# A hybrid decoder step on eight cores: first attention with rows of tokens, a two-part first unit and paced page gathers

**Trace summary.** The page is one execution under the profiler, slowest core; times in us unless marked ns, Lnnn a source line. Parts: engine busy times, 40 slices in busy tenths (PEclk is TensorE's granted clock), DMA queues, the critical chain, the costliest instruction groups (busy, mean ns, idle before and its releaser), DMA issues.

```text
span 801.5 us, 12528 instructions; the slowest of 8 cores (777.4 to 801.5 us)
## 1 busy us (share of the span) xinstructions
PE 738.1 (92%) x5401; PEld 687.4 (86%) x5401; DVE 479.1 (60%) x643; ACT 324.2 (40%) x418; POOL 72.5 (9%) x92
## 2 busy tenths in 40 slices
PE   0696999989998999999999998999999899999996
PEld 0696989645897999999999998999997578899996
DVE  1853233569568667456465465655565633499995
ACT  2531001356253444244243342433442333577773
POOL 2353010250000000000000001010000000000000
PEclk9997999989999999999999999999999879999999
DMA  8545153441043556456657944764675724599970
GB/s 216 205 152 164 53 191 116 150 134 31 2 158 120 174 202 214 157 193 210 212 181 239 274 158 139 238 244 166 239 258 181 227 102 158 162 331 340 345 267 27
DMA packets 23303, 146.91 MB, mean 183 GB/s; under 512 B 3103, under 2 KB 3151, under 8 KB 9616
## 3 DMA queue, kind: packets, MB, share of 16 engines
q1 hardware_dynamic: 15984, 111.98, 41.9%
q0 software_dynamic: 7264, 34.13, 13.5%
HBM read 142.94 MB, written 14.07 MB: 196 GB/s over the span
## 4 chain that ended last, share of the span: by engine, by line
PE 80%; DVE 10%; DMA 5%; ACT 2%; issue 2%; SPq 0%; DVEq 0%; ACTq 0%
PE pp L634 67%; DMA raw<-in_wts 3%; DVE wlo L1010 3%; DMA xr<-in_xb 2%; DVE h_lo L1100 2%; PE pp L903 2%; PE pp L888 2%; PE pp L827 1%; PE pp L804 1%; PE pp L711 1%; DVE v L1359 1%; PE pp L897 1%; ACT whi L1499 1%; PE pp L801 1%; PE pp L814 1%
## 5 line engine op out<-in xcount | busy, mean ns | idle before, releaser
L1010 DVE TENSOR_TENSOR wlo<-raw,whi 128x2048 fp32r<-128x2048 f32 x104 | 237.9, 2289 | 92.2 <-ACT whi L1499 91.0
L1499 ACT ACTIVATE whi<-raw 128x2048 fp32r<-128x2048 f32 x104 | 198.0, 1914 | 212.1 <-DMA raw<-in_wts 206.4
L634 PE MATMUL pp<-whi,h_hi 128*128 128x256 f32 (+1 forms) x528 | 153.2, 290 | 27.1 <-DVE h_lo L1100 26.4
L634 PE MATMUL pp<-wlo,h_hi 128*128 128x256 f32 (+1 forms) x528 | 150.2, 285 | 6.1 <-issue 6.1
L634 PE MATMUL pp<-whi,h_lo 128*128 128x256 f32 (+1 forms) x528 | 149.8, 284 | 0.7 <-issue 0.4
L634 PE MATMUL pp<-h_hi,whi 128*128 128x332 f32 (+2 forms) x448 | 140.1, 313 | 5.8 <-DVE h_lo L1100 5.6
L634 PE MATMUL pp<-h_lo,whi 128*128 128x332 f32 (+2 forms) x448 | 137.5, 307 | 0.0
L634 PE MATMUL pp<-h_hi,wlo 128*128 128x332 f32 (+2 forms) x448 | 137.4, 307 | 0.0
L634 PEld LDWEIGHTS pp<-whi,h_hi 128*128 128x128 f32 (+1 forms) x528 | 100.5, 190 | 30.2 <-issue 24.7
L634 PEld LDWEIGHTS pp<-wlo,h_hi 128*128 128x128 f32 (+1 forms) x528 | 100.7, 191 | 6.5 <-issue 6.5
L634 PEld LDWEIGHTS pp<-whi,h_lo 128*128 128x128 f32 (+1 forms) x528 | 100.9, 191 | 0.0
(11 more groups left out here) (259 smaller groups left out, 1153.8 us busy)
## 6 DMA issues: line engine op xcount, KB each, us to landing
raw<-in_wts SPq DMA_DIRECT2D x104, 1024.0 KB, 6.4
out_o_d<-in_d POOLq DMA_DIRECT2D x15, 544.0 KB, 6.4
vpage<-in_cache_v POOLq DMA_DIRECT2D x1, 3328.0 KB, 24.0
poolm<-in_poolm POOLq DMA_DIRECT2D x4, 664.0 KB, 7.0
kpage<-in_cache_k POOLq DMA_DIRECT2D x1, 2048.0 KB, 16.9
out_o_d<-in_d POOLq DMA_DIRECT2D x4, 504.0 KB, 5.2
x<-in_xa SPq DMA_DIRECT2D x2, 664.0 KB, 14.0
kpage<-in_cache_k POOLq DMA_DIRECT2D x1, 1280.0 KB, 11.8
```

The costliest lines, as they stand in the source:

```text
L634: last = pe.matmul(out, l, r, start=(k == 0 and m == 0), stop=(k == KT - 1 and m == 2))
L1010: dve.tensor_tensor(wlo_v[slot_of(n)], kw(raw[slot_of(n)]), whi_v[n % NW].bitcast(F32), ALU.subtract).then_inc(wlo_ready, 1)
L1499: act.activation(whi[n % NW][:, :], raw[slot_of(n)][:, :], ACT.Copy).then_inc(whi_ready, 1)
```

**Starting point.**

| what | value |
|---|---|
| time, median of 3 runs (lowest, highest) | 805.4 us (802.79, 809.13) |
| the profiled execution's own time | 803.33 us |
| its span, core 0, the slowest | 801.5 us |
| spans of cores 0 to 3 | 801.5, 800.2, 799.4, 790.7 us |
| spans of cores 4 to 7 | 779.9, 787.0, 788.1, 777.4 us |
| granted TensorE clock, median of each die | 0.968 and 0.982 |
| busy, core 0: TensorE, VectorE, ScalarE, GpSimd | 738.1 (92%), 479.1 (60%), 324.2 (40%), 72.5 (9%) us |
| share of TensorE in the chain that ended last | 80% |

**Task.**

```python
def rmsnorm(x, g):
    xf = x.astype(jnp.float32)
    y = xf * lax.rsqrt(jnp.mean(xf * xf, axis=-1, keepdims=True) + RMS_EPS)
    return (y * g.astype(jnp.float32)).astype(x.dtype)
...
def diff_attn_core(q, ks, vs, masks, lam, lam_init, subln_g):
    B, Tq = q.shape[:2]
    logits = jnp.concatenate([jnp.einsum('bqhmd,bkhmd->bhmqk', q, k) for k in ks], axis=-1).astype(jnp.float32) * (HD_B ** -0.5)
    logits = jnp.where(jnp.concatenate(masks, axis=-1), logits, -jnp.inf)
    p = jax.nn.softmax(logits, axis=-1)
    a = p[:, :, 0] - lam * p[:, :, 1]
...
    o = rmsnorm(o, subln_g) * (1.0 - lam_init)
    return o.reshape(B, Tq, D_B)
...
def even_mixer(h, w_in, w_out, a_mix, a_scale, b_lam, b_subln_g, lam_init, pool_hist, pos0, kv_past):
    B, T, _ = h.shape
    proj = h @ w_in
    u = proj[..., :D_A]
    q = proj[..., D_A:D_A + D_B].reshape(B, T, H_B, 2, HD_B)
    k_flat = proj[..., D_A + D_B:D_A + 2 * D_B].reshape(B, T, H_B, 2 * HD_B)
    v = proj[..., D_A + 2 * D_B:].reshape(B, T, H_B, 2 * HD_B)
...
    y = jnp.concatenate([a_out, o_b], axis=-1) @ w_out
```

**Patch.** The mask of the first attention is added on VectorE, in the instruction that takes the maximum (of negated scores, so ScalarE's exponent has scale -1), and no longer on TensorE. Weights are no longer scaled by the first softmax's sum ahead of the product; the output is. The product has tokens on the partitions, so the head norm takes one sum of squares per token and head (ScalarE, with an accumulated output), scales the tiles, and TensorE turns them into features by tokens; the high and low halves are read from PSUM. The pooled halves of the output projection are placed between the turns. The first weight unit runs in two parts over the contraction (blocks 0 to 3 of all five jobs, then 4 to 7), with a fifth bank, is evacuated unscaled and scaled later. GpSimd's squares go to ScalarE, in four large instructions. The key pages are gathered one per finished job, and two pool matrices are loaded between them.

```diff
-        mask0 = [at("mask00", W_T, 2 * SEQ, F32R), at("mask01", W_QKV + 5968, SEQ, F32R)]
-        mask0r = [mask0[0][:, 0:SEQ], mask0[0][:, SEQ:2 * SEQ], mask0[1][:, :]]
+        mask0 = [at("mask00", W_T, 2 * SEQ), at("mask01", W_QKV + 5968, SEQ)]
+        masks0 = [mask0[0][:, 0:SEQ], mask0[0][:, SEQ:2 * SEQ], mask0[1][:, :]]
...
+        o_t = at("o_t", W_QKV + 6480, 12 * P)[:, :].rearrange("p (i f) -> p i f", i=12)
+        o_s, hsq_s, v_s = (at(n, W_O + 32 * i, 32) for i, n in enumerate(("o_s", "hsq_s", "v_s")))
+        squared_t = at("squared_t", W_O + 96, P)
+        ssq, rr = at("ssq", W_O + 224, 12), at("rr", W_O + 240, 12)
...
-            def low_half_squares():
-
-                pool.wait_ge(s_x[0], 32)
-                for src, c0, w in half(0):
-                    last = pool.tensor_tensor(sq[0][:, 0:4, c0:c0 + w], src[:, 0:4, 0:w], src[:, 0:4, 0:w], ALU.mult)
-                last.then_inc(n_low_half, 1)
-                pool.wait_ge(n_low_half, 1)
-                pool.tensor_tensor(sq[0][:, 0:2, :], sq[0][:, 0:2, :], sq[0][:, 2:4, :], ALU.add).then_inc(n_low_half, 1)
-                pool.wait_ge(n_low_half, 2)
-                pool.tensor_tensor(sq[0][:, 0, :], sq[0][:, 0, :], sq[0][:, 1, :], ALU.add).then_inc(n_low_half, 1)
...
-            low_half_squares()
             pool.wait_ge(job_done, 1)
             for g in range(2):
                 load(poolm[g], a["poolm"][:, 4 * N1 * g:4 * N1 * (g + 1)].rearrange("p (i n) -> p i n", i=4), s_pm[g])
             pool.wait_ge(h_ready, SUMS[1])
             pool.wait_ge(n_sum, 1)
             pool.wait_ge(row_ready, 1)
-            pages_of(0, "k", 0, 8, flat(kpage), s_k[0][0])
-            pages_of(0, "k", 8, 16, flat(kpage0), s_k[0][1])
+            for p in range(16):
+                pool.wait_ge(job_done, JOB0[U_V] - 1 + p)
+                if p in (6, 11):
+                    g = p // 5 + 1
+                    pool.wait_ge(pm_ps, g - 1)
+                    load(poolm[g % 2], a["poolm"][:, 4 * N1 * g:4 * N1 * (g + 1)].rearrange("p (i n) -> p i n", i=4),
+                         s_pm[g % 2])
+                keys = kpage[:, p:p + 1] if p < 8 else kpage0[:, p - 8:p - 7]
+                pages_of(0, "k", p, p + 1, flat(keys), s_k[0][p // 8])
...
+            def first_unit():
+
+                pe.wait_ge(wlo_ready, 1)
+                for ks in (range(4), range(4, KT)):
+                    for J in range(JOB0[U_U + 1]):
+                        n, form, what, c0, w, i = JOBS[J]
+                        for k in ks:
+                            pe.wait_ge(h_ready, 2 * (k + 1))
+                            for m, (wt, act_) in enumerate(((whi_v[0], h_hi), (whi_v[0], h_lo), (wlo_v[0], h_hi))):
+                                last = pe.matmul(first_bank(J)[0:w, 0:256], act_[:, k, c0:c0 + w], wt[:, k, :],
+                                                 start=(k == 0 and m == 0), stop=(k == KT - 1 and m == 2))
+                        if ks[0]:
+                            last.then_inc(job_done, 1)
...
-                    if i == 2:
-                        pe.wait_ge(s_m0[1], 16)
-                    for m in range(2):
-                        pe.matmul(pp[2 + i % 2][0:w, 512 * m:512 * m + 512], ident_r[0:w, 0:w], mask0r[j][0:w, :],
-                                  start=True, stop=False)
                     for m in range(2):
                         last = pe.matmul(pp[2 + i % 2][0:w, 512 * m:512 * m + 512], q0[64 * m:64 * m + 64, h, c0:c0 + w],
-                                         k0[64 * m:64 * m + 64, h, TS:N0], start=False, stop=True)
+                                         k0[64 * m:64 * m + 64, h, TS:N0], start=True, stop=True)
...
-                        last = pe.matmul(bank[2 + i % 2][:, 0:w], v0[:, kb, P * h:P * h + P],
-                                         pt_p[i % 2][:, P * kb:P * kb + w], start=(kb == 0), stop=(kb == 3))
+                        last = pe.matmul(bank[2 + i % 2][0:w, 0:P], pt_p[i % 2][:, P * kb:P * kb + w],
+                                         v0[:, kb, P * h:P * h + P], start=(kb == 0), stop=(kb == 3))
...
+            def head_turn(h):
+
+                pe.wait_ge(hn["x"], h + 1)
+                for j, (c0, w) in enumerate(QT0):
+                    last = pe.transpose(bank[4 + h][:, c0:c0 + w], o_t[0:w, 3 * h + j, :], ident[0:w, 0:w])
+                last.then_inc(hn["t"], 1)
...
-            head_sums(0)
+            pe.wait_ge(wlo_ready, U_O + 2)
             sample_output(0)
-            head_sums(1)
+            head_turn(0)
+            pooled_half(2)
+            head_turn(1)
+            head_turn(2)
             sample_head_sums()
-            pooled_halves()
+            pooled_half(3)
+            head_turn(3)
+            pooled_half(0)
+            pooled_half(1)
...
+            def unscaled(J):
+
+                n, form, what, c0, w, i = JOBS[J]
+                dve.wait_ge(job_done, J + 1)
+                dve.tensor_copy(u0[0:w, i, 0:256], first_bank(J)[0:w, 0:256]).then_inc(job_free, 1)
+
+            def scale_first():
+
+                for i, (_, w) in enumerate(TOK0):
+                    dve.tensor_scalar(u0[0:w, i, 0:256], u0[0:w, i, 0:256], rt[0][0:w, i:i + 1], None, ALU.mult)
...
-                    sv = pp[2 + u][0:w, :].rearrange("p (m n) -> p m n", m=2)
-                    dve.tensor_reduce(st[0:w, 2 * u:2 * u + 2], sv, AX.X, ALU.max, negate=True).then_inc(p0["m"], 1)
+                    if i in (0, 2):
+                        dve.wait_ge(s_m0[i // 2], 16)
+                    for m in range(2):
+                        s_ = pp[2 + u][0:w, 512 * m:512 * m + 512]
+                        dve.tensor_tensor_reduce(out=s_, in0=s_, in1=masks0[j][0:w, :], scale=-1.0, scalar=-3 * NEG,
+                                                 op0=ALU.add, op1=ALU.min,
+                                                 accum_out=st[0:w, 2 * u + m:2 * u + m + 1]).then_inc(p0["m"], 1)
 
                 def combine(i):
                     w, u = QT0[HEADS0[i][1]][1], i % 2
                     rs = st[0:w, 16 + 2 * u:18 + 2 * u]
                     e0, e1 = e_p[u][0][0:w, :], e_p[u][1][0:w, :]
                     dve.wait_ge(p0["e"], i + 1)
+                    if i >= 2:
+                        dve.wait_ge(p0["o"], i - 1)
                     link(dve.reciprocal(rs, st[0:w, 8 + 2 * u:10 + 2 * u]))
-                    dve.tensor_scalar(e0, e0, rs[:, 0:1], None, ALU.mult)
-                    link(dve.tensor_tensor(rs[:, 1:2], rs[:, 1:2], neglam[0:w], ALU.mult))
+                    link(dve.tensor_scalar(rs[:, 1:2], rs[:, 1:2], st[0:w, 8 + 2 * u:9 + 2 * u], neglam[0:w], ALU.mult,
+                                           ALU.mult))
                     dve.scalar_tensor_tensor(out=e0, in0=e1, scalar=rs[:, 1:2], in1=e0, op0=ALU.mult,
                                              op1=ALU.add).then_inc(p0["a"], 1)
 
                 def output(i):
-                    h, j = HEADS0[i]
-                    c0, w = QT0[j]
-                    skip = 0 if j else TS
+                    w = QT0[HEADS0[i][1]][1]
                     dve.wait_ge(p0["pv"], i + 1)
-                    dve.tensor_copy(o_f[:, h, c0 + skip:c0 + w], bank[2 + i % 2][:, skip:w]).then_inc(p0["o"], 1)
+                    dve.tensor_scalar(o_t[0:w, i, :], bank[2 + i % 2][0:w, 0:P], st[0:w, 16 + 2 * (i % 2):17 + 2 * (i % 2)],
+                                      None, ALU.mult).then_inc(p0["o"], 1)
...
+            def head_scale():
+
+                dve.wait_ge(hn["sq"], len(HEADS0) + 1)
+                dve.tensor_scalar(rr[:, :], ssq[:, :], 1.0 / P, EPS, ALU.mult, ALU.add).then_inc(hn["v"], 1)
+                dve.wait_ge(hn["root"], 1)
+                link(dve.reciprocal(rr[:, :], rr[:, :]))
                 for h in range(4):
-                    v = v4[:, h, TS:N1]
-                    dve.wait_ge(hn["root"], h // 2 + 1)
-                    link(dve.reciprocal(v, v))
-                    if h == 0:
-                        dve.wait_ge(hn["s_sum"], 1)
-                        dve.tensor_scalar(v_s[:, :], bank[6][:, 0:4 * TS], 1.0 / P, EPS, ALU.mult,
-                                          ALU.add).then_inc(hn["s_v"], 1)
-                    dve.scalar_tensor_tensor(out=v, in0=o_f[:, h, TS:N1], scalar=hg[:, 0:1], in1=v, op0=ALU.mult,
-                                             op1=ALU.mult).then_inc(hn["x"], 1)
-                    if h == 0:
-                        dve.wait_ge(hn["s_root"], 1)
-                        link(dve.reciprocal(r_s, r_s))
-                        dve.scalar_tensor_tensor(out=r_s, in0=o_s, scalar=hg[:, 0:1], in1=r_s, op0=ALU.mult,
-                                                 op1=ALU.mult).then_inc(hn["s_x"], 1)
-                    if h == 1:
-                        dve.wait_ge(hn["s_hi"], 1)
-                        dve.tensor_tensor(m_lo[:, 4:8, 0:TS], r_s, m_hi[:, 4:8, 0:TS].bitcast(F32), ALU.subtract)
-                    if h:
```

(175 more changed lines are left out.)

16 lines of the change are left out of this document (removed).

**Estimate beforehand.** TensorE was taken to bound the kernel nearly everywhere the change acts, so its idle time counts. Opening 8, gathers 8, attention 3.5 and head norm 1.5 make 21 us off 805.4: 784 us, 775 to 796 in 8 of 10 cases.

**Effect.** Run time went down by 3.0%.

The changed kernel takes 781.5 us (median of 5 runs, 778.95 to 785.04) against 809.1 us for the kernel before (median of 5, 802.79 to 884.08): ratio 0.970, 95% interval 0.964 to 0.976. The ratio is taken over undisturbed runs only (the one of 884.08 us is left out), so it is not the quotient of the two medians. The forecast of 784 us (775 to 796) holds the time.

What follows compares the result with a forecast made beforehand.

Steps and rivals of the forecast that it cites:

- GpSimd's products: Opening: without them beside VectorE, its last low-half step should end near 26 us instead of 31.97 us.
- the opening: From the start through the first weight unit: the unit should end near 36 us instead of 44, 8 us less.
- The paced gathers: Gathering of 16 key pages: pacing by jobs should return some 8 to 9 us to the cores that end last.
- the unit in two parts: First weight unit: TensorE should have 48 matmuls, costing 5.78 us, done while VectorE's low halves still run.
- The attention's steps: Twelve attention steps: each should fall from about 3.0 to about 2.7 us, 3 to 4 us in all.
- The head norm: After the attention: dropping four reciprocals of 2.17 us but waiting in a new chain of turns saves 1 to 2 us.
- the eight partial products must still run: Head norm: the reason given for counting only 1 to 2 us from dropping four reciprocals.
- The other side: Strongest way to slower: masked maximum takes twice its bound, paced gathers still starve TensorE; near 812 us, slower 0.04.

**Why the prediction was right.**

The kernel became faster mainly because its gathers no longer stop TensorE: pacing them alone took 15 us off the kernel before. Removing GpSimd's products from beside VectorE shortened the opening by another 6 us, and the new attention with its head norm measured 4.9 us less when put in alone. The forecast counted 8, 8 and 5 us for the gathers, the opening and the attention with its head norm, 21 together. The time came out 2.5 us under the forecast of 784, because the terms of the opening and of the head norm were too large and that of the gathers was far too small. That these errors pull in opposite directions is luck, and so is part of the closeness of the total.

**The paced gathers: right in kind, too small, and the main cause.** The forecast gave 8 to 9 us for gathering the 16 key pages one per finished job of TensorE instead of in a burst, read from one 12 us stretch of core 0. With the paced gathers alone added to the kernel before, it took 791.7 us against 806.5, ratio 0.984 (0.981 to 0.987): 15 us of the total. With the burst put back into the changed kernel the time rose from 781.5 (highest run 785.04) to 800.4 us (lowest 789.51). Before the change, cores 0 to 3 took 66 to 68.5 us from the first high half to the first pooling matmul, and cores 4 to 7 took 55.4 to 55.9, and with paced gathers all eight took 55.4 to 56.2. The stretch that I read left out stalled time ahead of 60 us, and the slower matmuls that followed. Two stretches of the kernel before show them, the first of core 1, the second of core 0 (length, busy time of TensorE with its matmuls in brackets, weight loads, VectorE, ScalarE, GpSimd, granted clock, DMA share, GB/s):

```profile
54.00:58.00 4.00, 1.47 (x8) 1.13 (x7) 0.00 (x0) 0.00 (x0) 3.19 (x4) 0.84 0.69 211
...
66.00:72.00 6.00, 2.29 (x10) 2.00 (x9) 0.79 (x2) 0.00 (x0) 1.90 (x2) 0.50 0.58 166
```

Together the stall cost these cores 11 to 13 us each in the trace; where the rest of the 15 us went is not located.

**GpSimd's products: right, and they carry nearly the whole opening.** I forecast 8 us for the opening: 6 because VectorE's low halves would end near 26 us instead of 32, the rest from taking the first weight unit in two parts, and the unit would end near 36 us. The low halves did end at 25.4 us, the unit at 37.5. The opening (from the first high half to the first pooling matmul) shrank by 6.6 us on the cores that had no stall (cores 4 to 7, means 55.6 and 49.1). With GpSimd's four instructions put back it was 54.4 to 55.7 us, so nearly all of the gain hangs on them. With the first unit taken in whole it stayed at 49.4 to 49.8 us where both halves of the input came together. So the step that failed is that the unit in two parts, with 48 matmuls done meanwhile, was counted as a gain of its own at full speed. Two stretches of the changed kernel's core 2, 22.5 to 26 us and 26.3 to 30 us (columns as above):

```profile
22.50:26.00 3.50, 3.50 (x17) 3.50 (x18) 2.93 (x8) 3.00 (x7) 0.00 (x0) 1.00 0.99 396
26.30:30.00 3.70, 3.70 (x33) 3.70 (x33) 2.29 (x1) 3.70 (x4) 0.00 (x0) 1.00 0.20 84
```

TensorE is busy throughout in both and does about half as much in the first: a 256-column matmul starts every 0.213 us until 26.1 us, which is 256 columns at 1.2 GHz, and every 0.118 us after. The view gives a granted clock of 1.00 for both, so here the spacing shows the lower level and the view does not. The first nine of the 120 matmuls came no faster than VectorE's blocks (three per block of 0.80 us). The next 18, from 22.27 to 26.27 us, took 4.0 us where 18 x 0.118 = 2.1 us would do: 1.9 us lost, worked out from these spacings. With the unit taken in whole, all the slow matmuls fell into the time in which it waits for its blocks anyway. The Trainium skill, page "TensorE: Matmul & The Clock Gate", Part 1, has TensorE start at half its clock and reach the full one only once it has been busy; the two spacings agree with that.

**The attention's steps: right where the clock held.** I forecast 0.3 us for each of the twelve steps, 3 to 4 us: two masked maxima of 0.75 us in place of a 1.21 us reduction, less a scaling of 0.50 us and TensorE's mask matmuls. VectorE's own terms give less, 1.21 + 0.50 - 1.50 = 0.21 us per step or 2.5 us, so the sum was not what its terms said. The masked maximum measured 0.71 us, plus 0.14 us for reading its accumulated value, most of it overlapped: a step of VectorE's work takes 2.70 us in the timeline. The quickest core of the kernel before needed 33.3 us from the first turn to the twelfth, the quickest with the new attention 30.3 us (30.4 in the changed kernel's own trace): 3 us. The mean of the eight cores fell by only 0.9 us (34.8 to 33.9), and by 1.4 to 2.7 us in the five other traces with the new attention. Cores 1 and 3 of the changed kernel took 36.7 and 36.8 us, and core 1 had a granted clock of 0.58 from 152 to 158 us. Ahead of the steps another 1.5 us went, which the forecast had not counted.

**The head norm: wrong.** For the head norm that scales tiles with tokens on the partitions and then turns them, I forecast 1 to 2 us less, since four reciprocals of 2.17 us go. The stretch from the last turn of weights to the last matmul of the projection's first two units grew from 26.4 to 27.1 us (26.3 to 27.0 in the four other traces with this order of work), so nothing was gained. The failed step is that "the eight partial products must still run" at their usual price. VectorE scales all twelve tiles (2.23 us) before it hands over the sample's product. TensorE waits 3.0 us for that on every core, and on core 2 it then runs twelve matmuls at a granted clock of 0.50 in 3.41 us, where 1.9 us is usual. With those twelve matmuls moved into the wait, 0.9 us of waiting was left, the stretch fell to 24.0 us and the kernel took 776.1 us in its one run. The stretch is then 2.4 us shorter than in the kernel before: the forecast's saving was there, and the wait used it up.

**The other side.** The forecast named one way to a slower kernel, ending near 812 us: a masked maximum that takes twice its estimated 0.75 us, and gathers that starve TensorE even when paced. Neither happened (0.71 us, and no idle time of TensorE from 40 us to the first pooling matmul on any core). The 812 us does not add up either: 805.4, plus 12 steps of 1.2 us, plus 8 us of idle time, less the opening's 8 us is 820 us; it is 812 only if the 8 us of idle time are a gain that fails to come.

**What stays open.** Why a burst of gathers stops TensorE was not tried. TensorE waited for nothing that the profile shows (13.5 us of "issue" on core 3 with the burst put back). Late instructions are a poor suspect: on that core no packet of the instruction queues came between 60.6 and 80.0 us, yet TensorE ran without a break again from 74 us on. Nor is it known why the stall hits only one die, and there not always all cores. It is not tied to cores 0 to 3: in a run of the kernel before on another chip, cores 4 to 7 had spans of 796.6 to 801.6 us and cores 0 to 3 of 786.0 to 789.9; no trace shows the stretch in it. From the output projection on, the cores differ by up to 10 us within one kernel (566 to 576 us after the change), and the mean of that part fell from 572.0 to 569.6 us without a cause in the diff; the other five kernels with the new attention have means of 567.2 to 572.3, so this may be spread.

**What to carry to other kernels.**

When cores that run the same program fall into two groups, compare them stretch by stretch before reading the slowest alone: the length that one group has more is what can be had, and the work that shares that stretch (here sixteen gathers in a row) is the first suspect. Pace gathers that are not needed soon by finished jobs of the engine that must not stop. Work on an idle engine is not free if the engine that sets the pace must take turns with it (here a 0.56 us operation grew to more than 2 us), and a reordering that left TensorE idle for 3.0 us cost the slower matmuls behind it too.

**What the runs showed of the hardware.**

- A burst of 16 indirect gathers (256 KB each, issued about every 1.25 us) left TensorE with 3 matmuls in 6 us on one core and undisturbed on two cores of the other die at 251 and 296 GB/s; one gather per finished job, mostly 2.85 us apart, disturbed no core.
- GpSimd and VectorE took turns, instruction by instruction: VectorE's 0.56 us operation took 2.20 to 2.71 us beside a GpSimd product or sum of 2.39 or 2.40 us. The Trainium skill, page "SBUF — State Buffer", section "SBUF: two separate sides", says of the port pair that these two engines share that, with two VectorE inputs in SBUF beside a GpSimd instruction that reads it, the one that starts first has the pair for its whole instruction and the other "fully blocks"; the trace agrees in each of the four pairs looked at.
- An operation with a mask, a minimum and an accumulated output on PSUM, 128 x 512, took 0.71 us, with 0.14 us for reading the value.
- TensorE's granted clock was 0.50 (1.2 of 2.4 GHz) after a wait of 3.0 us, and a 332-column matmul then started every 0.277 us instead of every 0.152. With the wait cut to 0.9 us it still fell to that level on three of eight cores.
